# Attention in a hybrid decoder block: the values stand still as two column tiles, the transposed weights of four heads move past them

## The chip, the cores and the metric

One core of one Trainium2 chip runs the whole kernel in one launch. The metric is the device time of that core in microseconds (us), as the median of several executions. The core has a matmul engine (TensorE: PE in the profile, PEld for its weight loads), VectorE (DVE), ScalarE (ACT), GpSimd (POOL) and SyncE (SP), which here only issues DMAs. Each runs its own list of instructions in order, and semaphores tie the lists together.

## The reference, cut to what matters

The block computes sparse attention and a gated linear recurrence side by side, merges them, and ends with a feed-forward network. The part at hand is the attention over 1024 tokens with 8 heads of 64 features and 2 groups of keys and values (heads 0 to 3 read group 0, heads 4 to 7 group 1). A query sees the keys that an indexer chose; before this stage the choice is already written as a mask with the bias in it.

```python
s = jnp.einsum('bqgrd,bqkgd->bqgrk', qg, ksel).astype(jnp.float32) * attn_scale + bias
s = jnp.where(valid[:, :, None, None, :], s, -jnp.inf)
p = jax.nn.softmax(s, axis=-1).astype(vsel.dtype)
o = jnp.einsum('bqgrk,bqkgd->bqgrd', p, vsel)
y_attn = attn @ w_branch_attn[layer]
```

## The kernel before, in words

Everything is written out by hand: buffers are offsets in one arena, and each engine's order is the order of its code. The attention stage takes the query blocks of 128 tokens from the last to the first (`ORDER`, b = 7 to 0) and in each the 8 heads (`ITEMS`, 64 items of a block and a head). Block b has b + 1 key chunks of 128. Two heads are a pair, and a loop over j = 0 to 33 (`PAIRS` is 32) sets the order on each engine, so four pairs make a block: j = 0 to 3 is b = 7, j = 4 to 7 is b = 6, and so on.

A pair passes through these steps.

1. PE `scores(j)` (L1752): queries against keys for both heads, each head on its own 64 rows of the array, into `pp[1]` and `pp[2]`. For b of 4 and more it waits until DVE has read the pair before (`s_read`); for narrower blocks the tiles hold two pairs.
2. POOL `near` (L917) adds bias and mask. DVE `read_scores(i)` (L2202 far part, L2205 near part) adds mask and scores into `s_buf` and takes the row extreme.
3. ACT `softmax(i)` (L1284): exp with its row sum, into `p_buf` (two of them).
4. PE `turn(i)`, one pair later: transposes `p` chunk by chunk (helper `turn4`, L1464) into banks 6 and 7; ACT `unload(i)` (L1293) copies the first four chunks out, DVE `unload_rest(i)` (L2230) the others where b is 4 or more (`WIDE`, the first 32 items). Each waits for the copy before it.
5. PE `weigh(i)`, another pair later: the transposed weights stand still, 64 columns of values move, b + 1 products for each head (helper `whole`, L1458), so the result is by tokens.
6. After each block DVE `attn_norm` (L2212, L2213) scales by the reciprocal sums, PE `attn_out` transposes four tiles, ACT `attn_out` (L1298) rounds them to `attn_hi`, DVE `attn_rest` (L2220) forms the remainder `attn_lo`.

In the same loop DVE scales the recurrence's output (`rec_norm`, L2171, in j = 2 to 5). At the end PE transposes that output (`rec_turned`, 8 times), and after it the product with `w_branch_attn` and `w_branch_rec` begins (L518 to L520), with weights that SP loads into `raw` (L709).

Of the kernel before, what the change touches and what calls it, by code (L numbers as in the profile page):

```python
# [87 lines left out]
def build(nc, ctx, T):  # L88
# [71 lines left out]
    pT = [at(C0 + 1024 * i, NT, P) for i in range(4)]  # L160
    near = [at(G0 + 10240 + 256 * i, 256) for i in range(2)]
    attn_tok = at(G0 + 10752, 512)
# [78 lines left out]
    rinv = sb("rinv", [P, 8])  # L241
    far_max = sb("far_max", [P, 2])
# [77 lines left out]
    pick_ready = sem("pick_ready")  # L320
# [40 lines left out]
    at_full = sem("at_full")  # L361
# [137 lines left out]
    def raw_count(n):  # L499

        return 32 * (n // 4 + 1) if n < KD else 16 * (KD // 4) + 16 * (n // 4 + 1)
# [71 lines left out]
    def ff_raw(p, i=0):  # L573

        return i * 32 + (16 * (KD // 4) + 16 * (S_FF // 4 + p + 1))
# [36 lines left out]
    def _(sp):  # L612
# [91 lines left out]
        wbr = [T[n][0].rearrange("(k p) c -> p k c", p=P) for n in ("w_branch_attn", "w_branch_rec")]  # L704
        for m in range(KD):
            if m >= 4:
                raw_free(m)
            for r in range(2):
                sp.dma_start(raw[:, m % 4, 4 * P * r:4 * P * (r + 1)].rearrange("p (k c) -> p k c", c=P),  # L709
                             wbr[r][:, :, m * P:(m + 1) * P]).then_inc(raw_full[m % 4], 16)  # L710
# [282 lines left out]
    def _(act):  # L993
# [293 lines left out]
        def unload(i):  # L1287
            b, h = ITEMS[i]
            if i >= 4:
                act.wait_ge(pv_full, i - 3)  # L1290
            n = min(4, b + 1)
            act.wait_ge(pt_full, PT_GROUPS[i] + 1)
            act.activation(pT[i % 4][:, 0:n, :], bank[6 if i < WIDE else 6 + i % 2][:, 0:n * P].rearrange("p (c t) -> p c t", t=P),  # L1293
                           ACT.Copy).then_inc(pt_free, 1)

        def attn_out(b):
            act.wait_ge(at_full, b + 1)
            act.activation(attn_hi[:, :, ORDER[b] * P:(ORDER[b] + 1) * P], bank[b % 2].rearrange("p (c t) -> p c t", t=P), ACT.Copy).then_inc(attn_hi_ready, 1)  # L1298

        for j in range(PAIRS + 1):  # L1300
# [5 lines left out]
            if j == 1:  # L1306
                rec_root()
            if j >= 7 and j % 4 == 3:
# [3 lines left out]
        for n in range(2 * RH):  # L1312
# [138 lines left out]
    def _(pe):  # L1451
# [47 lines left out]
        pe.wait_ge(pick_ready, 1)  # L1499
# [270 lines left out]
        def weigh(i):  # L1770
            b, h = ITEMS[i]
            pe.wait_ge(pt_free, i + 1)
            if i < WIDE:
                pe.wait_ge(pt_free2, i + 1)
            turn_of = i // NH
            if h == 0 and turn_of >= 2:
                pe.wait_ge(attn_lo_ready, turn_of - 1)
            whole(bank[turn_of % 2][:, h * HD:(h + 1) * HD],
                    [(pT[i % 4][:, c, :], v_tok[:, c, (h // 4) * HD:(h // 4 + 1) * HD]) for c in range(b + 1)]).then_inc(pv_full, 1)

        def attn_out(b):
            pe.wait_ge(o_read, b + 1)
            turn4(bank[b % 2], [attn_tok[:, m * P:(m + 1) * P] for m in range(4)]).then_inc(at_full, 1)

        for j in range(PAIRS + 2):
            if j < PAIRS:
                scores(j)
            for e in range(2):
                if 1 <= j <= PAIRS:
                    turn(2 * (j - 1) + e)  # L1790
                if j >= 2:
                    weigh(2 * (j - 2) + e)
            if j >= 7 and j % 4 == 3:
                attn_out(j // 4 - 1)
            if j == PAIRS:
                for n in range(4):
                    rec_turned(n)
        for n in range(4, 2 * RH):
            rec_turned(n)
        attn_out(NT - 1)  # L1800
# [86 lines left out]
    def _(dve):  # L1887
# [14 lines left out]
        link(dve.memset(vrows[:, :], 1.0))  # L1902
        dve.wait_ge(cact_ready, 1)
# [6 lines left out]

        dve.wait_ge(ident_ready, 1)
        dve.tensor_reduce(pick[:, :], ident[:, 0:P:32], AX.X, ALU.add).then_inc(pick_ready, 1)
# [294 lines left out]

        def attn_norm(b):
            dve.wait_ge(pv_full, NH * (b + 1))
            if b:  # L2210
                dve.wait_ge(at_full, b)
# [288 lines left out]
```

## Time and profile before

| | |
|---|---|
| median of 3 runs | 1752.25 us (1749.62 to 1752.76) |
| profiled execution | 1748.6 us, span 1746.8 us, so 1.8 us lie around the span |
| PE busy | 1614.1 us, 92% of the span |
| DVE, ACT, POOL busy | 1024.0, 712.1, 512.0 us |
| attention stage | 656.25 to 815.01 us of the span |

The profile counts an engine as busy from an instruction's start to its modelled end. The matmuls of PE overlap, so the distance from one group's start to the next tells more than the sum of durations. One matmul of full-precision numbers shows as two records. "PEclk" is the granted share of TensorE's clock: 1.00 is 2.4 GHz and 0.50 is 1.2 GHz. A row of busy time by stretch holds the stretch, its length, the busy us of PE, PEld, DVE, ACT and POOL with their counts of instructions in brackets, then PEclk, the DMA share and GB/s. A row in order of time holds start, duration, engine, line, and in square brackets the idle time before it with what ended it.

### The profile page before, as it was taken

Reading aid. Unit: us, or ns where it says so; the run is one execution under the profiler, and the core shown is the slowest. Engines: PE = TensorE matmul, PEld = TensorE weight load, DVE = VectorE, ACT = ScalarE, POOL = GpSimd, SP = SyncE. Lnnn points to the kernel's source line nnn. Section 1 sums busy time; section 2 is a strip of 40 time slices with the busy share of each in tenths; the row PEclk is TensorE's granted clock in tenths of the full one; section 3 lists DMA queues with packets and bytes.
Section 4 is the critical chain, followed back from the end, with each engine's and each line's share of the span. In section 5 each row is a group of like instructions: output and inputs, shape, how many; then the busy total and the mean of one; then the engine's idle time right before and its main releaser. Section 6 shows DMA issues by size and latency. Waiting matters only on the chain.

```text
span 1746.8 us, 21924 instructions
## 1 busy us (share of the span) xinstructions
PE 1614.1 (92%) x7851; PEld 1307.4 (75%) x7851; DVE 1024.0 (59%) x1674; ACT 712.1 (41%) x1129; POOL 512.0 (29%) x381
## 2 busy tenths in 40 slices
PE   4997999999999998998989958999999998999996
PEld 3783477888888886887877746888888887887875
DVE  5677999754747477654434479555555554334343
ACT  5226513265665556564012344333433332222232
POOL 2310022243444522231001165455445443002002
PEclk9999999999999999998999978999999999999998
DMA  9561211221212232001452411223222224643441
GB/s 331 206 229 45 73 49 49 89 87 36 68 49 72 68 129 71 2 1 61 145 193 97 132 49 48 85 85 97 72 72 89 79 94 135 245 145 131 142 170 58
DMA packets 133806, 177.94 MB, mean 102 GB/s; under 512 B 9438, under 2 KB 91481, under 8 KB 133724
## 3 DMA queue, kind: packets, MB, share of 16 engines
q1 hardware_dynamic: 125082, 157.98, 27.7%
q10 hardware_dynamic: 8066, 16.78, 2.5%
q0 software_dynamic: 576, 2.10, 0.3%
q8 instruction: 50, 0.82, 0.2%
q14 instruction: 32, 0.26, 0.0%
HBM read 143.79 MB, written 32.52 MB: 101 GB/s over the span
## 4 chain that ended last, share of the span: by engine, by line
PE 70%; issue 15%; DVE 7%; ACT 4%; POOL 2%; DMA 1%; SPq 0%; POOLq 0%; DVEq 0%; ACTq 0%
PE pp L518 18%; PE pp L520 18%; PE pp L519 18%; PE pp L1458 6%; PE pp L1464 3%; PE pp L1643 3%; PE pp L1752 2%; DVE arena L2003 2%; DVE cb_lo L2346 1%; POOL x L923 1%; DVE h_part L2321 1%; PE pp L1633 0%; DVE wp_lo L2330 0%; DVE h_raw L1973 0%; ACT arena L1132 0%
## 5 line engine op out<-in xcount | busy, mean ns | idle before, releaser
L518 PE MATMUL pp<-cb_hi,wp_hi 128*128 128x512 f32 x616 | 243.2, 395 | 19.4 <-DVE cb_lo L2346 11.2
L519 PE MATMUL pp<-cb_lo,wp_hi 128*128 128x512 f32 x616 | 242.5, 394 | 0.0
L520 PE MATMUL pp<-cb_hi,wp_lo 128*128 128x512 f32 x616 | 242.2, 393 | 0.0
L934 POOL TENSOR_TENSOR wp_sum<-raw 128x512 f32<-128x512 f32 x110 | 147.8, 1351 | 203.8 <-PE pp L520 203.1
L2330 DVE TENSOR_TENSOR wp_lo<-wp_sum,wp_hi 128x512 fp32r<-128x512 f32 x110 | 96.8, 882 | 151.9 <-ACT wp_hi L1358 151.8
L830 POOL TENSOR_TENSOR e_lo<-arena,e_hi 128x1024 fp32r<-128x1024 f32 (+1 forms) x38 | 94.9, 2500 | 296.8 <-ACT e_hi L1017 296.8
L518 PE MATMUL pp<-hT_hi,e_hi 128*128 128x512 f32 x416 | 168.6, 405 | 7.3 <-POOL hT_lo L822 5.9
L2025 DVE TENSOR_SCALAR_CACHE_REDUCE arena<-arena,bound 128x384 bf16<-128x384 f32 (+2 forms) x192 | 169.5, 942 | 0.8
L519 PE MATMUL pp<-hT_lo,e_hi 128*128 128x512 f32 x416 | 164.4, 395 | 0.0
L520 PE MATMUL pp<-hT_hi,e_lo 128*128 128x512 f32 x416 | 164.4, 395 | 0.0
L518 PEld LDWEIGHTS pp<-cb_hi,wp_hi 128*128 128x128 f32 x616 | 117.4, 191 | 46.3 <-issue 21.8
L518 PE MATMUL pp<-w_hi,hid_hi 128*128 128x512 f32 x352 | 139.4, 396 | 13.4 <-DVE hid_lo L2275 9.7
L2419 DVE TENSOR_TENSOR w_lo<-raw,w_hi 128x1024 fp32r<-128x1024 f32 x44 | 56.1, 1275 | 149.7 <-ACT w_hi L1418 149.7
L1358 ACT ACTIVATE wp_hi<-wp_sum 128x512 fp32r<-128x512 f32 x110 | 69.5, 632 | 181.8 <-POOL wp_sum L934 181.8
L520 PE MATMUL pp<-w_hi,hid_lo 128*128 128x512 f32 x352 | 138.7, 394 | 0.0
L519 PE MATMUL pp<-w_lo,hid_hi 128*128 128x512 f32 x352 | 138.6, 394 | 0.0
L520 PEld LDWEIGHTS pp<-cb_hi,wp_lo 128*128 128x128 f32 x616 | 117.4, 191 | 24.8
L519 PEld LDWEIGHTS pp<-cb_lo,wp_hi 128*128 128x128 f32 x616 | 117.4, 191 | 24.2
L1418 ACT ACTIVATE w_hi<-raw 128x1024 fp32r<-128x1024 f32 x44 | 46.6, 1060 | 182.2 <-PE pp L520 182.2
L1458 PE MATMUL pp<-arena 128*128 128x64 f32 (+2 forms) x760 | 114.3, 299 | 2.0 <-DVE arena L1989 1.6
L1458 PEld LDWEIGHTS pp<-arena 128*128 128x128 f32 x760 | 96.3, 193 | 18.4 <-issue 16.2
L518 PEld LDWEIGHTS pp<-hT_hi,e_hi 128*128 128x128 f32 x416 | 79.1, 190 | 25.7 <-issue 7.0
(251 smaller groups left out, 3250.7 us busy)
## 6 DMA issues: line engine op xcount, KB each, us to landing
arena<-in_w_ada SPq DMA_DIRECT2D x48, 512.0 KB, 7.8
raw<-in_w_ffn_down SPq DMA_DIRECT2D x44, 512.0 KB, 3.5
arena<-in_w_in SPq DMA_DIRECT2D x33, 512.0 KB, 3.8
raw<-in_w_ffn_gate SPq DMA_DIRECT2D x22, 512.0 KB, 4.5
raw<-in_w_ffn_up SPq DMA_DIRECT2D x22, 512.0 KB, 5.1
hidden_t<-stage SPq DMA_DIRECT2D x22, 512.0 KB, 3.1
hid_in<-hidden_t SPq DMA_DIRECT2D x44, 256.0 KB, 3.7
gates_t<-arena ACTq DMA_DIRECT2D x32, 256.0 KB, 2.1
```

The lines of the kernel that those rows point to most:

```text
L518: nc.tensor.matmul(out, ah, bh, start=start and k == 0, stop=False)
L519: nc.tensor.matmul(out, ah, bl, start=False, stop=False)
L520: last = nc.tensor.matmul(out, al, bh, start=False, stop=stop and k == len(pairs) - 1)
L830: pool.tensor_tensor(lo, raw_tile, hi.bitcast(F32), ALU.subtract).then_inc(e_lo_ready, 1)
L934: pool.tensor_tensor(wp_sum[n % 4], ff_weight(m, a), ff_weight(m, b), op).then_inc(sum_ready, 1)
L1358: act.activation(wp_hi[n % 4][:, :], src, ACT.Copy).then_inc(hi_ready, 1)
L1458: last = pe.matmul(out, a, b, start=(k == 0), stop=(k == len(pairs) - 1))
L1464: last = pe.transpose(dst[:, c * P:(c + 1) * P], a, ident[:, :])
L1643: last = pe.matmul(bank[6 + u % 2][:, c * 64:(c + 1) * 64], z[:, c * P:(c + 1) * P], later[:, c, :, 1, :], start=True, stop=True)
L2025: dve.tensor_scalar(chosen[counts[0] % 2][:, 0:n], W[b], bound[:, j:j + 1].bitcast(F32), None, ALU.is_ge, ALU.add, accum_out=count[:, j:j ...
L2330: dve.tensor_tensor(wp_lo[n % 4][:, :], src, wp_hi[n % 4][:, :].bitcast(F32), ALU.subtract).then_inc(lo_ready, 1)
L2419: dve.tensor_tensor(w_lo[(u + 1) % 2][:, :], raw[:, u % 4, :], w_hi[(u + 1) % 2][:, :].bitcast(F32), ALU.subtract).then_inc(lo_ready, 1)
```

## The change

`weigh` no longer belongs to an item but to a block. The values of a chunk stand still, 64 columns for each group in its own half of the array's columns, and the transposed weights of the group's four heads move as 512 columns. For each chunk that makes two matmuls, one for each group. All 2(b + 1) of a block stand together in the row, behind `scores` of the second pair of the next block (`j % 4 == 1`). The result is by features: group g on partitions 64g to 64g + 63, heads beside each other.

The transposed weights of eight heads must therefore be kept: `pT_group` holds them for one block, and the copies of the next block (`unload`, `unload_rest`) wait for the block's `weigh`. `attn_scale` on DVE takes the reciprocals and spreads them over 512 columns (`rinv_wide`); PE `rinv_turned` turns these with four products against the identity; ACT `rinv_copy` takes them to SBUF; DVE `attn_norm` multiplies. The four closing transposes go. The rows of `w_branch_attn` come in another order, so SP issues three DMAs for each of the 8 weight tiles, not two. The reduction that makes `pick` moves forward in DVE's opening.

```diff
@@ -157,9 +157,12 @@
     p_buf = [at(G0 + 6144 + 1024 * i, SEQ) for i in range(2)]
-    pT = [at(C0 + 1024 * i, NT, P) for i in range(4)]
+    pT_group = [at(C0, 4, SEQ), at(G0, 4, SEQ)]
+    pT_last = at(E0 + 1024, NH, P)
     near = [at(G0 + 10240 + 256 * i, 256) for i in range(2)]
-    attn_tok = at(G0 + 10752, 512)
+    rinv_wide = at(G0 + 10752, 4, 2, HD)
+    rinv_rows = at(G0 + 11264, 512)
+    attn_raw = at(G0 + 13824, 512)
@@ -239,6 +242,10 @@
     rinv = sb("rinv", [P, 8])
+    def pT(b, h):
+        return pT_group[h // 4][:, h % 4, 0:P * (b + 1)].rearrange("p (c t) -> p c t", t=P) if b else pT_last[:, h:h + 1, :]
     far_max = sb("far_max", [P, 2])
@@ -498,7 +506,7 @@
-        return 32 * (n // 4 + 1) if n < KD else 16 * (KD // 4) + 16 * (n // 4 + 1)
+        return 48 * (n // 4 + 1) if n < KD else 32 * (KD // 4) + 16 * (n // 4 + 1)
@@ -701,13 +709,14 @@
         gv = gates_d.rearrange("(g m p) t -> p m g t", g=2, p=P)
-        wbr = [T[n][0].rearrange("(k p) c -> p k c", p=P) for n in ("w_branch_attn", "w_branch_rec")]
+        wbr = T["w_branch_rec"][0].rearrange("(k p) c -> p k c", p=P)
         for m in range(KD):
                 raw_free(m)
-            for r in range(2):
-                sp.dma_start(raw[:, m % 4, 4 * P * r:4 * P * (r + 1)].rearrange("p (k c) -> p k c", c=P),
-                             wbr[r][:, :, m * P:(m + 1) * P]).then_inc(raw_full[m % 4], 16)
+            for g in range(2):
+                rows = T["w_branch_attn"][0][4 * HD * g:4 * HD * (g + 1), m * P:(m + 1) * P].rearrange("(k p) c -> p k c", p=HD)
+                sp.dma_start(raw[HD * g:HD * (g + 1), m % 4, 0:4 * P].rearrange("p (k c) -> p k c", c=P), rows).then_inc(raw_full[m % 4], 16)
+            sp.dma_start(raw[:, m % 4, 4 * P:8 * P].rearrange("p (k c) -> p k c", c=P), wbr[:, :, m * P:(m + 1) * P]).then_inc(raw_full[m % 4], 16)
             if m == 3:
@@ -1286,16 +1295,24 @@
             b, h = ITEMS[i]
-            if i >= 4:
-                act.wait_ge(pv_full, i - 3)
+            if i >= NH:
+                act.wait_ge(pv_full, i // NH)
             n = min(4, b + 1)
             act.wait_ge(pt_full, PT_GROUPS[i] + 1)
-            act.activation(pT[i % 4][:, 0:n, :], bank[6 if i < WIDE else 6 + i % 2][:, 0:n * P].rearrange("p (c t) -> p c t", t=P),
+            act.activation(pT(b, h)[:, 0:n, :], bank[6 if i < WIDE else 6 + i % 2][:, 0:n * P].rearrange("p (c t) -> p c t", t=P),
                            ACT.Copy).then_inc(pt_free, 1)
+        def rinv_copy(b):
+            act.wait_ge(rows_full, b + 1)
+            if b:
+                act.wait_ge(o_read, b)
+            act.activation(rinv_rows, bank[(b + 1) % 2], ACT.Copy).then_inc(rows_copied, 1)
         def attn_out(b):
-            act.wait_ge(at_full, b + 1)
-            act.activation(attn_hi[:, :, ORDER[b] * P:(ORDER[b] + 1) * P], bank[b % 2].rearrange("p (c t) -> p c t", t=P), ACT.Copy).then_inc(attn_hi_ready, 1)
+            act.wait_ge(o_read, b + 1)
+            act.activation(attn_hi[:, :, ORDER[b] * P:(ORDER[b] + 1) * P], attn_raw.rearrange("p (c t) -> p c t", t=P), ACT.Copy).then_inc(attn_hi_ready, 1)
@@ -1305,11 +1322,16 @@
                 rec_root()
+            if j >= 6 and j % 4 == 2:
+                rinv_copy(j // 4 - 1)
             if j >= 7 and j % 4 == 3:
                 split_hi(act, j - PAIRS + 4)
-        for n in range(2 * RH):
+        for n in range(4):
+            turned_hi(n)
+        rinv_copy(NT - 1)
+        for n in range(4, 2 * RH):
             turned_hi(n)
@@ -1767,37 +1788,45 @@
-        def weigh(i):
-            b, h = ITEMS[i]
-            pe.wait_ge(pt_free, i + 1)
-            if i < WIDE:
-                pe.wait_ge(pt_free2, i + 1)
-            turn_of = i // NH
-            if h == 0 and turn_of >= 2:
-                pe.wait_ge(attn_lo_ready, turn_of - 1)
-            whole(bank[turn_of % 2][:, h * HD:(h + 1) * HD],
-                    [(pT[i % 4][:, c, :], v_tok[:, c, (h // 4) * HD:(h // 4 + 1) * HD]) for c in range(b + 1)]).then_inc(pv_full, 1)
-        def attn_out(b):
-            pe.wait_ge(o_read, b + 1)
-            turn4(bank[b % 2], [attn_tok[:, m * P:(m + 1) * P] for m in range(4)]).then_inc(at_full, 1)
+        def weigh(x):
+            b = ORDER[x]
+            pe.wait_ge(pt_free, NH * (x + 1))
+            if b >= 4:
+                pe.wait_ge(pt_free2, NH * (x + 1))
+            if x:
+                pe.wait_ge(rows_copied, x)
+            for c in range(b + 1):
+                for g in range(2):
+                    p = pT_group[g][:, :, c * P:(c + 1) * P] if b else pT_last[:, 4 * g:4 * g + 4, :]
+                    last = pe.matmul(bank[x % 2][HD * g:HD * (g + 1), :], v_tok[:, c, HD * g:HD * (g + 1)], p, start=(c == 0), stop=(c == b))
+            last.then_inc(pv_full, 1)
+        def rinv_turned(x):
+            pe.wait_ge(wide_ready, x + 1)
+            if x:
+                pe.wait_ge(o_read, x)
+            for k in range(4):
+                last = pe.matmul(bank[(x + 1) % 2][:, k * P:(k + 1) * P], rinv_wide[:, k].rearrange("p g d -> p (g d)"), ident[:, :], start=True, stop=True)
+            last.then_inc(rows_full, 1)
                 scores(j)
+            if j >= 5 and j % 4 == 1:
+                weigh(j // 4 - 1)
+            if j >= 6 and j % 4 == 2:
+                rinv_turned(j // 4 - 1)
             for e in range(2):
                     turn(2 * (j - 1) + e)
-                if j >= 2:
-                    weigh(2 * (j - 2) + e)
-            if j >= 7 and j % 4 == 3:
-                attn_out(j // 4 - 1)
             if j == PAIRS:
                     rec_turned(n)
+        rinv_turned(NT - 1)
         for n in range(4, 2 * RH):
             rec_turned(n)
-        attn_out(NT - 1)
         pe.wait_ge(attn_lo_ready, NT)
@@ -1900,6 +1929,8 @@
         link(dve.memset(vrows[:, :], 1.0))
+        dve.wait_ge(ident_ready, 1)
+        link(dve.tensor_reduce(pick[:, :], ident[:, 0:P:32], AX.X, ALU.add))
         dve.wait_ge(cact_ready, 1)
@@ -2205,29 +2233,37 @@
+        def attn_scale(b):
+            dve.wait_ge(p_ready, NH * (b + 1))
+            if b:
+                dve.wait_ge(rows_full, b)
+            link(dve.reciprocal(rinv[:, :], rsum[:, NH * (b % 2):NH * (b % 2) + NH]))
+            dve.tensor_copy(rinv_wide, rinv[:, :].rearrange("p (g k) -> p k g", g=2).unsqueeze(3).broadcast_to([P, 4, 2, HD])).then_inc(wide_ready, 1)
         def attn_norm(b):
-            dve.wait_ge(pv_full, NH * (b + 1))
+            dve.wait_ge(pv_full, b + 1)
+            dve.wait_ge(rows_copied, b + 1)
             if b:
-                dve.wait_ge(at_full, b)
-            link(dve.reciprocal(rinv[:, :], rsum[:, NH * (b % 2):NH * (b % 2) + NH]))
-            dve.tensor_tensor(attn_tok.rearrange("p (h c) -> p h c", c=HD), bank[b % 2].rearrange("p (h c) -> p h c", c=HD),
-                              rinv[:, :].unsqueeze(2).broadcast_to([P, NH, HD]), ALU.mult).then_inc(o_read, 1)
+                dve.wait_ge(attn_lo_ready, b)
+            dve.tensor_tensor(attn_raw, bank[b % 2], rinv_rows, ALU.mult).then_inc(o_read, 1)
             cols = slice(ORDER[b] * P, (ORDER[b] + 1) * P)
-            dve.tensor_tensor(attn_lo[:, :, cols], bank[b % 2].rearrange("p (c t) -> p c t", t=P), attn_hi[:, :, cols].bitcast(F32),
+            dve.tensor_tensor(attn_lo[:, :, cols], attn_raw.rearrange("p (c t) -> p c t", t=P), attn_hi[:, :, cols].bitcast(F32),
                               ALU.subtract).then_inc(attn_lo_ready, 1)
             n = b - 3
-            if i >= 4:
-                dve.wait_ge(pv_full, i - 3)
+            if i >= NH:
+                dve.wait_ge(pv_full, i // NH)
             dve.wait_ge(pt_full, PT_GROUPS[i] + 2)
-            dve.tensor_copy(pT[i % 4][:, 4:4 + n, :], bank[7][:, 0:n * P].rearrange("p (c t) -> p c t", t=P)).then_inc(pt_free2, 1)
+            dve.tensor_copy(pT(b, h)[:, 4:4 + n, :], bank[7][:, 0:n * P].rearrange("p (c t) -> p c t", t=P)).then_inc(pt_free2, 1)
@@ -2245,8 +2281,10 @@
                 split_lo(dve, j - PAIRS + 4)
-            if j >= 6 and j % 4 == 2:
-                attn_norm((j - 6) // 4)
+            if j >= 4 and j % 4 == 0:
+                attn_scale(j // 4 - 1)
+            if j >= 7 and j % 4 == 3:
+                attn_norm(j // 4 - 1)
             if j >= 8 and j % 4 == 0:
```

The first place is PE's row at the second pair of b = 6 (j = 5). Before, from `scores(5)` on: L1752 are scores, L1464 transposes of the weights, L1458 the values' products.

```order
L1752 MATMUL pp<-arena 128x512 [waits s_read]
L1752 MATMUL pp<-arena 128x512
L1752 MATMUL pp<-arena 128x384 x2
L1464 MATMUL pp<-ident,arena 128x128 [waits pt_free,p_ready]
L1464 MATMUL pp<-ident,arena 128x128 x3
L1464 MATMUL pp<-ident,arena 128x128 [waits pt_free2]
L1464 MATMUL pp<-ident,arena 128x128 x2
L1458 MATMUL pp<-arena 128x64 [waits pt_free2,pt_free]
L1458 MATMUL pp<-arena 128x64 x7
```

The same place of the changed kernel: L1773 are scores, L1802 the values' products of the whole block b = 7, L1486 transposes, L1811 the reciprocals' turning.

```order
L1773 MATMUL pp<-arena 128x512 [waits s_read]
L1773 MATMUL pp<-arena 128x512
L1773 MATMUL pp<-arena 128x384 x2
L1802 MATMUL pp<-arena 64x512 [waits pt_free2,pt_free]
L1802 MATMUL pp<-arena 64x512 x15
L1486 MATMUL pp<-ident,arena 128x128 [waits pt_free,p_ready]
L1486 MATMUL pp<-ident,arena 128x128 x3
L1486 MATMUL pp<-ident,arena 128x128 [waits pt_free2]
L1486 MATMUL pp<-ident,arena 128x128 x2
```

Sixteen products of 512 columns now stand between the scores and the transposes of one pair, and none follows the transposes of the others.

The second place is DVE's row in the same iteration of the changed kernel: L2230 and L2233 read the scores, L2266 is `unload_rest`.

```order
L2230 ISA arena,far_max<-pp,arena 128x640 [waits p_ready,near_ready,s_full]
L2230 ISA far_max 128x1
L2233 ISA arena,nmax<-pp,arena,far_max 128x256 [waits far_done]
L2233 ISA nmax 128x1
L2266 COPY arena<-pp 128x384 [waits pt_full,pv_full]
L2230 ISA arena,far_max<-pp,arena 128x640 [waits p_ready,near_ready,s_full]
L2230 ISA far_max 128x1
L2233 ISA arena,nmax<-pp,arena,far_max 128x256 [waits far_done]
L2233 ISA nmax 128x1
```

This order is the same as before, but the copy's `pt_full` now comes from a transpose that stands behind the sixteen products, and the read of the pair's second head stands behind the copy.

## Rows read from the trace of the kernel before

**Rows 1.** Busy time by block, b = 7 to b = 0 with the close.

```profile
656.25:683.23 26.98, 22.47 (x145) 15.79 (x145) 18.50 (x52) 20.12 (x42) 6.59 (x10) 0.94 0.35 96
683.23:710.42 27.19, 27.19 (x215) 22.76 (x214) 20.83 (x63) 13.40 (x24) 5.85 (x8) 1.00 0.01 2
710.42:734.10 23.68, 23.68 (x192) 20.10 (x191) 13.87 (x43) 13.14 (x25) 5.83 (x8) 1.00 0.01 1
734.10:754.27 20.17, 20.17 (x167) 17.44 (x167) 11.74 (x43) 11.83 (x25) 5.86 (x8) 1.00 0.00 1
754.27:770.90 16.63, 16.63 (x127) 13.23 (x126) 8.94 (x37) 10.77 (x25) 5.85 (x8) 1.00 0.01 3
770.90:784.03 13.13, 13.13 (x103) 10.58 (x103) 7.40 (x35) 9.17 (x26) 5.84 (x8) 1.00 0.00 0
784.03:793.64 9.61, 9.61 (x80) 7.91 (x79) 4.52 (x19) 7.27 (x26) 5.12 (x8) 1.00 0.01 2
793.64:815.01 21.37, 14.47 (x101) 12.51 (x101) 13.27 (x33) 14.39 (x41) 2.60 (x6) 0.84 0.11 33
```

**Rows 2.** Instructions by time in block b = 6: start, duration, engine, idle before.

```profile
692.82 1.90 PE L1458 MATMUL pp<-arena 128*128 128x64 f32 x16
694.56 0.93 PE L1464 MATMUL pp<-ident,arena 128*128 128x128 f32 x7
695.33 1.90 PE L1458 MATMUL pp<-arena 128*128 128x64 f32 x16
...
695.60 0.56 DVE L2230 COPY arena<-pp 128x384 f32<-128x384 f32 x1 [0.40 <-PE pp L1464]
...
697.16 1.77 PE L1752 MATMUL pp<-arena 64*128 64x512 f32 x8
...
698.86 0.98 PE L1464 MATMUL pp<-ident,arena 128*128 128x128 f32 x7
```

**Rows 3.** Groups of instructions of one shape in the stage: busy, mean ns.

```profile
L1458 PE MATMUL pp<-arena 128*128 128x64 f32 x576 | 72.0, 271 | 0.0
L1458 PEld LDWEIGHTS pp<-arena 128*128 128x128 f32 x576 | 70.4, 194 | 0.0
L2202 DVE CUSTOM_DVE_ANT_0 arena<-pp,arena 128x640 f32<-128x640 f32 x8 | 6.6, 820 | 3.6 <-PE pp L1752 3.6
```

**Rows 4.** Instructions by time, column tiles of 32 early in the kernel.

```profile
50.34 3.64 PE L1481 MATMUL pp<-arena,c_wide 128*32 128x512 f32 x32
53.91 1.95 PE L1488 MATMUL pp<-pick,arena 128*128 128x1 f32 x16
```

**Rows 5.** Chain that ended last, 128x128 products just before the stage.

```profile
652.17 3.35 PE pp L1458 x30
```

**Rows 6.** Instructions by time, the third pair of b = 7 (j = 2).

```profile
668.65 1.99 PE L1752 MATMUL pp<-arena 64*128 64x512 f32 x8 [0.84 <-DVE nmax L2205]
...
670.64 0.96 DVE L2202 CUSTOM_DVE_ANT_0 arena<-pp,arena 128x768 f32<-128x768 f32 x1 [1.53 <-PE pp L1752]
...
672.05 0.69 DVE L2230 COPY arena<-pp 128x512 f32<-128x512 f32 x1
672.65 0.95 DVE L2202 CUSTOM_DVE_ANT_0 arena<-pp,arena 128x768 f32<-128x768 f32 x1
...
674.05 0.08 DVE L2205 DVE_READ_ACCUMULATOR2_ANT nmax<- 128x1 f32 x1
```

**Rows 7.** Instructions of ACT by time in block b = 3.

```profile
766.02 0.60 ACT L1293 ACTIVATE arena<-pp 128x512 f32<-128x512 f32 x1
766.51 0.71 ACT L1284 ACTIVATE arena<-arena,nmax 128x512 f32<-128x512 f32 x1
```

**Rows 8.** Busy time in stretches of 4 us; columns as in rows 1.

```profile
168.00:172.00 4.00, 2.92 (x18) 1.29 (x16) 3.64 (x4) 2.66 (x4) 0.00 (x0) 1.00 0.00 0
800.00:804.00 4.00, 1.94 (x14) 1.57 (x13) 2.87 (x10) 2.58 (x11) 0.87 (x2) 0.65 0.01 2
804.00:808.00 4.00, 4.00 (x22) 4.00 (x22) 0.83 (x4) 2.69 (x9) 0.00 (x0) 0.50 0.02 6
```

More of the change, by code:

```diff
@@ L319, in build @@
     col_full = sem("col_full")
-    pick_ready = sem("pick_ready")
     turned_act = sem("turned_act")
@@ L360, in build @@
     o_read = sem("o_read")
-    at_full = sem("at_full")
+    wide_ready = sem("wide_ready")
+    rows_full = sem("rows_full")
+    rows_copied = sem("rows_copied")
     attn_hi_ready = sem("attn_hi_ready")
@@ L573, in ff_raw @@
     def ff_raw(p, i=0):
-        return i * 32 + (16 * (KD // 4) + 16 * (S_FF // 4 + p + 1))
+        return i * 32 + (32 * (KD // 4) + 16 * (S_FF // 4 + p + 1))
     def ff_weight(m, part):
@@ L1498, in _ @@
         pe.wait_ge(vcol_ready, 1)
-        pe.wait_ge(pick_ready, 1)
         ada_parts(0)
@@ L1909, in _ @@
         dve.tensor_tensor(lb_e[:, RH:2 * RH], lb1, lb[:, :], ALU.subtract).then_inc(lb_ready, 1)
-        dve.wait_ge(ident_ready, 1)
-        dve.tensor_reduce(pick[:, :], ident[:, 0:P:32], AX.X, ALU.add).then_inc(pick_ready, 1)
         def turned(g):
```

## Prediction

> **What bounds the kernel now.** I read the page first: PE is busy for 92% of the span, so work removed from it is worth looking at. Then I cut the attention stage into its blocks [rows 1]. In the six blocks from 683.23 to 793.64 us PE shows no idle time, while DVE is busy for 47 to 77% and ACT for 49 to 76%. So PE sets the pace there. In the first block and in the last with its close it waits (22.47 of 26.98 us busy, 14.47 of 21.37).
>
> Third, the order in time inside a block [rows 2]. A pair of b = 6 takes 1.70 us of scores (697.16 to 698.86), then for each head some 0.8 us of transposes (694.56 to 695.33) and 1.74 us of values' products (692.82 to 694.56). The products fill what would otherwise be waiting: while PE works on them, DVE reads the scores, ACT exponentiates, and the next transposes come free.
>
> **What goes.** The old products are 576 records, two for each of 288 matmuls [rows 3]. Sixteen records take 1.74 us from start to next start [rows 2], so 0.109 us each and 62.8 us in all. The closing transposes are 32, at 0.109 us each 3.5 us (seven take 0.77 us).
>
> **What comes.** For each of 36 chunks, two matmuls of 512 columns side by side. The nearest row is that of the column tiles of 32 [rows 4]: 32 records, 16 matmuls of 512 columns, four tiles wide, take 3.57 us to the next start, or 0.85 us for a round in which all tiles work at once. With tiles of 64 two work at once, and I take the same 0.85 us a chunk: 30.7 us. If they didn't overlap it would be 1.71 us a chunk, 61.4 us. I take the overlap, because the scores, two tiles wide in the other direction, also show it: four matmuls in 1.70 us where 896 columns would alone take 1.49 us twice over [rows 2]. The reciprocals' turning is four 128x128 products; 30 records took 3.35 us [rows 5], so 0.89 us for each block, 7.1 us in all. PE's work so falls by some 28 us. That is not the gain, since the work is moved as well as made shorter.
>
> The Trainium skill ("TensorE: Matmul & The Clock Gate", section "Measured speedup vs the span model" and what stands ahead of it) speaks against the cheap price: it says that weight loads overlap running matmuls only when the row group differs, and column tiles share theirs. By that the 144 loads, at 0.19 us a load [rows 3], would add up to 27 us if each showed in full. The row disagrees: its 32 loads fit into the 3.57 us with the moving columns. I follow the row.
>
> **The pair without its filler.** The trace shows what a pair costs when no product stands behind the transposes. At j = 2 [rows 6] scores start at 668.65, DVE begins to read at 670.64, copies the upper chunks at 672.05, reads the second head from 672.65, and is done at 674.13; the next scores could start 0.15 us later, 5.63 us after the first. PE's own transposes fit inside. `scores` waits for exactly this read, so it is the floor of a plain pair for wide blocks. A block further it shrinks by 0.21 us of scores (128 columns; 0.85 us for 512) and 0.13 us for each of three DVE steps (0.95 for 768 columns in rows 6, 0.82 for 640 in rows 3): 5.03 us for b = 6, 4.43 for b = 5, 3.83 for b = 4. Before, the average pair took 6.80, 5.92 and 5.04 us [rows 1].
>
> **The pair with the burst.** At j % 4 == 1 the products of the last block stand between scores and transposes. DVE reads the first head meanwhile, then stands at `unload_rest`, whose transposes are behind the products; the second read stands behind that, the next scores behind the second read, and ACT's exponentials behind both. So nothing but one read and one exponential hides the burst. For b = 6: scores 1.70, eight chunks 6.82 and 0.17 for the change of tile shape, transposes 0.82 (0.77 and my 0.05 for the change of shape), then 0.27 until the copy starts (695.33 to 695.60 in rows 2), copy 0.47, second read 1.35, 0.15 to the next scores: 11.75 us. For b = 5 it is 10.3, for b = 4 8.9.
>
> **The pair after it** carries `rinv_turned` ahead of its transposes: 1.70 + 1.06 + 0.82 + 0.27 + 0.47 + 1.35 + 0.15 = 5.8 us, 0.8 over the plain pair.
>
> **The sum by block**, against rows 1:
>
> b = 7: the first two pairs are as before (12.4 us to the scores at 668.65), then 5.63, then some 7.0, where DVE's eight scalings of `rec_norm` and ACT's table loads still hold the line (my estimate: 0.8 and 0.6 over a plain pair). 25.0 against 26.98, -2.0 us.
> b = 6: 3 x 5.03 + 11.75 + 0.8, and 1.0 for the scalings and `attn_scale` that push its first pair: 28.7 against 27.19, +1.5.
> b = 5: 3 x 4.43 + 10.3 + 0.8 = 24.4 against 23.68, +0.7.
> b = 4: 3 x 3.83 + 8.9 + 0.8 = 21.2 against 20.17, +1.0.
> b = 3: no copy by DVE and two pairs of scores in flight, so ACT is the floor: an unload every 0.49 us and an exponential of 0.71 [rows 7], 1.2 us for each of 8 heads, two 512-column copies (`rinv_copy` and `attn_out`, 0.5 each of spacing), the burst of five chunks 4.4, and 0.5 of handovers: 15.6 against 16.63, -1.0.
> b = 2: 8 x 1.0 + 1.0 + 3.6 + 0.5, and 0.95 because in narrow blocks PE reaches the burst before the last head's transposes (0.44), their way to ACT (0.3) and the copy are through: 14.1 against 13.13, +1.0.
> b = 1: 8 x 0.8 + 1.0 + 2.7 + 0.5 + 0.95 = 11.6 against 9.61, +2.0.
> b = 0 and the close: the burst of b = 1 (1.9) with its wait (0.95), and two turnings of reciprocals (2.1) with their way over DVE, PE, ACT and DVE again, against the small products, the transposes and waits they replace (2.5): +2.4.
>
> Together +5.6 us on the profiled execution's 1748.6, so 1754.2. The median lay 3.65 above the profiled time; I put the same on top: about 1758 us.
>
> **Priced at nothing.** The reciprocals spread over 512 columns cost DVE some 0.7 us [rows 6], as a copy of 512 columns does, in place of a multiplication of that size; plain pairs leave DVE idle during scores, and without that cover it is 0.7 us a block. The eight extra DMA issues of SP run while PE has ten microseconds for each weight tile. The moved reduction waits for a semaphore that was up long before. The keeping of eight heads' weights adds no further wait: the copies of block b - 1 begin at j = 5, where their transposes stand behind the same burst anyway.
>
> **The rivals.**
> 1. *The array's work decides* (0.14, the other side). For it: PE is busy without a gap in six blocks [rows 1]. Then the stage loses up to 28 us, 1724 us. The Trainium skill ("TensorEngine Tiling (Array Packing)", section "Performance Considerations") lists this very exchange for a moving side of 64 columns, with up to twice the speed; the halving of 62.8 to 30.7 us agrees with that, and by it alone the kernel would be at 1724 us. Against it: the plain pair's 5.63 us is a chain through DVE, whatever PE does. The point from which it decides: if more than 9 of the burst's 30.7 us are hidden behind reads and exponentials beyond what I took, the time falls by 3.5 us or more.
> 2. *A wash* (0.20): the handovers are 0.1 us shorter than I take in some 25 pairs, and the narrow blocks wait less. Then +5.6 shrinks to between +3 and -3 us, 1750 to 1755 us.
> 3. *The clock falls too* (0.10). The stage shows full clock with PE busy for 2.92 of 4 us [rows 8], but after a stretch with 1.94 of 4 it stood at 0.50, 1.2 GHz. The new narrow pairs leave PE idle for about half of the time. If blocks 3 to 0 ran at 1.2 GHz, PE's 20 us or so there would double and half of that would be exposed: +8 more, 1766 us.
> 4. *The tiles don't overlap, or their loads show* (0.05): another 27 to 31 us on the chain, 1785 to 1789 us.
>
> My forecast has 0.51. What a measurement of this kernel can tell from no change is about 0.2%, 3.5 us. Slower takes the forecast, less a little of its lower end, rival 3 and rival 4: 0.65. Same takes rival 2 with that lower end: 0.21. The range runs from 1750, the lower end of the wash, to 1766, the clock's case.
>
> **What would show each step.** Scores of j = 5 and j = 6 should start 11 to 12 us apart, those of plain pairs of b = 6 about 5.0. The products' records should fill 6.8 us for eight chunks, and twice that in rival 4. PE's idle time in the blocks should be put down to DVE's `nmax` and copies and to ACT, and DVE's own wait to PE's transposes. If the scores of j = 6 start earlier than the second read allows, or plain pairs of b = 6 fall well under 5 us, the prediction is wrong.

## The result and the profile after

The changed kernel takes 1756.78 us in the median of 20 runs (1752.71 to 1761.31), the kernel before 1751.68 (20 runs, 1747.07 to 1754.9). The ratio is 1.0032 with a 95% interval from 1.0024 to 1.0040: slower by 4 to 7 us. The forecast was 1758 us, 5.6 us more than before. The profiled execution has a span of 1755.5 us, and PE is busy for 1598.0 us of it, 16 us less than before. That is less than the 28 us that the working takes off the array, because busy time counts a matmul to its modelled end: seven transposes show 0.93 us though the next group starts 0.77 us after them [rows 2]. Wherever PE waits, this end counts as busy, and in the stage it now waits 51 times, before 8 times; at some 0.2 us each that is some 8 us (an estimate).

The same cut into blocks as [rows 1], b = 7 to b = 0 with the close; columns as there.

```profile
659.15:683.41 24.26, 16.31 (x81) 8.57 (x81) 16.82 (x48) 18.90 (x41) 5.86 (x9) 0.93 0.44 100
683.41:712.33 28.92, 24.60 (x130) 12.91 (x130) 21.52 (x67) 13.96 (x26) 5.85 (x8) 0.94 0.00 1
712.33:736.43 24.10, 20.17 (x119) 10.94 (x119) 14.17 (x45) 13.35 (x27) 5.86 (x8) 1.00 0.00 1
736.43:757.27 20.84, 17.56 (x107) 9.77 (x107) 12.30 (x45) 12.10 (x27) 5.84 (x8) 1.00 0.00 1
757.27:772.89 15.62, 14.36 (x79) 7.10 (x79) 9.13 (x38) 9.89 (x24) 5.71 (x8) 1.00 0.01 2
772.89:786.66 13.77, 11.99 (x68) 5.94 (x67) 8.44 (x37) 9.55 (x27) 5.64 (x9) 1.00 0.00 0
786.66:797.86 11.20, 9.42 (x56) 4.78 (x55) 5.83 (x21) 7.85 (x27) 5.81 (x9) 1.00 0.01 1
797.86:821.42 23.56, 16.13 (x90) 10.24 (x89) 15.24 (x38) 16.26 (x48) 3.09 (x7) 0.84 0.07 22
```

PE now waits in every block, 4.3 us of 28.92 at b = 6, where [rows 1] shows none. Its busy time in the stage is 130.5 us against 147.4, and the stage is longer all the same: 162.27 us against 158.76. Of this, 0.5 us goes with a lower clock: in the first pair of b = 6 (683.41 to 689.88, 6.47 us) the granted clock was 0.74, where the kernel before had 1.00 in the whole block. The same pair of a kernel with the same order there took 5.94 us at full clock (`one_turned`, below), and the three pairs behind it take 22.45 us in both.

The groups of the new instructions follow; mean ns stands behind the busy time. Busy time and means run to the modelled ends. What the next group waits for is the distance of starts, and by that the prices were near: 7.02 us for eight chunks below, 1.0 for the turning (1.06 with its change of shape in the forecast).

```profile
L1802 PE MATMUL pp<-arena 128*64 128x512 f32 x144 | 34.0, 619 | 1.8 <-ACT arena L1302 1.8
L1802 PEld LDWEIGHTS pp<-arena 128*64 128x64 f32 x144 | 9.9, 141 | 21.5 <-issue 17.7 <-ACT arena L1302 3.7
L1811 PE MATMUL pp<-ident,arena 128*128 128x128 f32 x64 | 9.3, 288 | 0.0
L2242 DVE COPY arena<-rinv 128x512 f32<-128x512 f32 x8 | 4.7, 588 | 0.3
```

The pair with the burst in block b = 6, in order of time (start, duration, idle time before in brackets):

```profile
689.88 1.77 PE L1773 MATMUL pp<-arena 64*128 64x512 f32 x8 [0.61 <-DVE nmax L2233]
...
691.59 7.09 PE L1802 MATMUL pp<-arena 128*64 128x512 f32 x32
...
694.38 0.08 DVE L2233 DVE_READ_ACCUMULATOR2_ANT nmax<- 128x1 f32 x1
...
698.61 0.98 PE L1486 MATMUL pp<-ident,arena 128*128 128x128 f32 x7
699.36 0.60 ACT L1302 ACTIVATE arena<-pp 128x512 f32<-128x512 f32 x1 [8.36 <-PE pp L1486]
699.69 0.56 DVE L2266 COPY arena<-pp 128x384 f32<-128x384 f32 x1 [5.23 <-PE pp L1486]
...
700.17 0.81 DVE L2230 CUSTOM_DVE_ANT_0 arena<-pp,arena 128x640 f32<-128x640 f32 x1
...
701.44 0.08 DVE L2233 DVE_READ_ACCUMULATOR2_ANT nmax<- 128x1 f32 x1
...
701.57 1.77 PE L1773 MATMUL pp<-arena 64*128 64x512 f32 x8 [0.52 <-DVE nmax L2233]
```

This is the chain of the forecast, step for step. The 32 records of sixteen products run from 691.59 to 698.61. DVE is done with the first head at 694.46 and then stands idle for 5.23 us, until the transposes behind the products give it the copy at 699.69. The second read follows the copy, and the next scores the second read. ACT stands idle for 8.36 us. From scores to scores it is 11.69 us; 11.75 was forecast.

### The profile page after: what moved, and what is told of

Read it like the earlier page. It is cut to its first block, busy times and chain, and to the rows that moved or that the text cites. A ratio compares the mean times of both kernels' runs of the same rounds, so it can differ in the third digit from the quotient of the medians.

```text
span 1755.5 us, 21135 instructions
## 1 busy us (share of the span) xinstructions
PE 1598.0 (91%) x7451; PEld 1256.2 (72%) x7451; DVE 1028.2 (59%) x1682; ACT 713.9 (41%) x1137; POOL 512.2 (29%) x381
## 4 chain that ended last, share of the span: by engine, by line
PE 66%; issue 16%; DVE 9%; ACT 5%; POOL 2%; DMA 1%; SPq 0%; POOLq 0%; DVEq 0%; ACTq 0%
PE pp L526 18%; PE pp L528 18%; PE pp L527 18%; PE pp L1664 3%; PE pp L1480 2%; DVE arena L2031 2%; PE pp L1802 2%; PE pp L1773 2%; PE pp L1486 1%; DVE arena L2230 1%; DVE cb_lo L2384 1%; POOL x L932 1%; DVE h_part L2359 1%; ACT arena L1293 1%; PE pp L1503 1%
## 5 line engine op out<-in xcount | busy, mean ns | idle before, releaser
L1486 PE MATMUL pp<-ident,arena 128*128 128x128 f32 x432 | 65.8, 294 | 34.0 <-DVE arena L1954 10.6
L1486 PEld LDWEIGHTS pp<-ident,arena 128*128 128x128 f32 x432 | 50.8, 149 | 59.1 <-issue 39.3
```

What stands on the lines that cost most here:

```text
L1486: last = pe.transpose(dst[:, c * P:(c + 1) * P], a, ident[:, :])
```

## The experiments

Below, "theory 1" is the forecast's: the chain of scores, reads and copies sets the pace, and the products stand exposed in it. Where a pair's length is given, it runs from the start of its scores to the start of the next. Whole-kernel times are compared with 1756.78 us for the changed kernel where nothing else is said, the stage's with 162.27 us. One thing has to be kept apart: the second pair of the stage took 5.64 us in some profiles and 7.1 to 8.0 in others, since PE's clock stood at half there, in the kernel before as in the changed one (7.26 and 7.09 us). The first pair of b = 6 took 5.93 or 5.94 us in some and 6.42 to 6.54 in others for the same reason. By the names of the runs below, the changed kernel, `two_and_two`, `halves`, `quarters` and `quarters_late_turn` have both; `half_chunks`, `one_turned`, `group_by_group`, `read_first` and `thirds` have neither, so their stages are 2.0 us shorter than the changed kernel's by the clock alone. The kernels were also measured at different times, with medians of the kernel before from 1751.7 to 1753.3 us; where a ratio to it is given, that is the safer measure.

**Half the chunks.**

```diff
-            for c in range(b + 1):
+            for c in range((b + 2) // 2):
...
-                    last = pe.matmul(..., start=(c == 0), stop=(c == b))
+                    last = pe.matmul(..., start=(c == 0), stop=(c == (b + 2) // 2 - 1))
```

> The changed kernel with only the first half of each block's chunks multiplied (20 of 36 rounds of two products; the result lacks the rest). Theory 1, the chain through the reads sets the pace and the products stand exposed in it: each round of 0.85 us left out comes off the time, 16 rounds, so 13 us less than the changed kernel in the stage, of which the pair with the products behind the scores shows nearly all; plain pairs stay at 5.0 us for b = 6. Rival, the products are hidden behind reads and exponentials for a third or more, and the loss has another cause: at most 9 us less.

The time is 1742.73 us (1741.81 to 1743.49), 14.0 less, ratio to the kernel before 0.9953 (0.9934 to 0.9973). Scores and products in block b = 6 of this kernel:

```profile
686.55 1.77 PE L1773 MATMUL pp<-arena 64*128 64x512 f32 x8 [0.61 <-DVE nmax L2233]
688.26 3.65 PE L1802 MATMUL pp<-arena 128*64 128x512 f32 x16
694.81 1.77 PE L1773 MATMUL pp<-arena 64*128 64x512 f32 x8 [0.52 <-DVE nmax L2233]
700.62 1.77 PE L1773 MATMUL pp<-arena 64*128 64x512 f32 x8 [0.71 <-DVE nmax L2233]
```

The pair with the products takes 8.26 us and not 11.69: 3.43 less for four rounds, 0.86 each. The others are as they were (5.81 and 4.95 us). The stage takes 147.39 us, 14.9 less; without the 2.0 us of the clock that is 12.9, or 15 of the 16 rounds (the last block shows none). So nearly every microsecond of products is a microsecond of the stage; the rival, a third of them hidden, is out.

**The kernel before without most of its products.**

```diff
-                    [... for c in range(b + 1)]).then_inc(pv_full, 1)
+                    [... for c in range(1)]).then_inc(pv_full, 1)
```

> The kernel before with one chunk multiplied for each head and not b + 1 (64 of 288 products, the result lacks the rest). It removes about 49 us of array work. Theory 1: the chain of scores, two reads and a copy shows as the floor, 5.0 us a pair at b = 6, and the stage falls by only 25 to 32 us, with the array idle for 35 us and more. Rival, the array's work decides: the stage falls by 40 us or more.

The time is 1725.81 us against 1752.26, ratio 0.9857 (0.9831 to 0.9883). Its blocks b = 6 to 4, columns as in [rows 1]:

```profile
684.91:707.91 23.00, 18.76 (x110) 12.18 (x110) 21.79 (x67) 13.39 (x25) 5.83 (x8) 0.93 0.00 1
707.91:725.46 17.55, 14.80 (x103) 10.59 (x103) 13.69 (x44) 13.06 (x26) 5.88 (x9) 1.00 0.01 2
725.46:740.85 15.39, 13.09 (x95) 9.71 (x95) 11.71 (x44) 11.84 (x26) 6.14 (x9) 1.00 0.01 1
```

The stage takes 130.91 us, 28 less, though 49 us of array work are gone. The last pair of b = 6 takes 4.95 us, to the hundredth what it takes in the changed kernel. So this is the floor that the loop of scores and reads gives, with or without products; 5.03 was forecast. PE shows 24.9 us idle in the stage, not the 35 expected. In this order of the loop cheaper products can bring about these 28 us and hardly more: one of the b + 1 products of a head is still in, and the second pair had 0.7 us more of slow clock than before (7.96 against 7.26).

**The turning of the reciprocals.**

```diff
-            for k in range(4):
+            for k in range(1):
```

> The changed kernel with one of the four products that turn the reciprocals (three quarters of the reciprocals are left out, the copy stays). Theory 1: these products stand in the chain of the pair after the burst, so 0.67 us come off for each of seven or eight blocks, 3 to 5 us less than the changed kernel. Rival, they are hidden behind DVE's read: nothing changes.

The time is 1751.16 us (ratio to the kernel before 0.9996, 0.9984 to 1.0008), 5.6 less than the changed kernel. The stage takes 156.89 us, 5.4 less, and 2.0 of the difference are the clock in the two pairs named above, so 3.4 us come from the edit, 0.64 to 0.68 in each of the blocks b = 5 to 1. That is within the 3 to 5 expected. The pair that holds the turning falls from 5.02 to 4.36 us at b = 5 and from 4.43 to 3.76 at b = 4, 0.66 and 0.67. At b = 6 it stays at 5.80, since there DVE's `rec_norm` holds the line. So the turning is exposed as forecast from b = 5 on, and at b = 6 it is hidden.

**One group after the other, and two chunks at a time.**

```diff
-            for c in range(b + 1):
-                for g in range(2):
+            for g in range(2):
+                for c in range(b + 1):
```

> The changed kernel with all chunks of group 0 first and then all of group 1, the same products. If two column tiles work side by side only when their products alternate in the row, the eight chunks of b = 7 take 13.6 us and not 6.8, and the whole is up to 30 us slower than the changed kernel. If each tile had its own row of waiting products, the order would change nothing. I expect the first, 27 to 31 us.

It is 1774.96 us, ratio to the kernel before 1.0138 (1.0106 to 1.0169), 18 us over the changed kernel and not the 27 to 31 expected. The stage takes 178.46 us, 16.2 more, or 18.2 at the same clock. The pair with the burst takes 16.89 us at b = 6, 5.2 more and not 6.8. The weight loads of the burst in this kernel:

```profile
693.30 0.14 PEld L1802 LDWEIGHTS pp<-arena 128*64 128x64 f32 x1 [0.29 <-issue]
693.73 0.20 PEld L1802 LDWEIGHTS pp<-arena 128*64 128x64 f32 x3 [0.29 <-issue]
694.15 0.20 PEld L1802 LDWEIGHTS pp<-arena 128*64 128x64 f32 x2 [0.23 <-issue]
694.58 0.20 PEld L1802 LDWEIGHTS pp<-arena 128*64 128x64 f32 x2 [0.23 <-issue]
695.07 0.14 PEld L1802 LDWEIGHTS pp<-arena 128*64 128x64 f32 x1 [0.29 <-issue]
```

One load every 0.43 us is one tile at work; around the change from group 0 to group 1 two go at a time for three steps. So both tiles work together only for a few records about the change. A second order asks how few.

```diff
-            for c in range(b + 1):
-                for g in range(2):
+            for c, g in [(c, g) for c0 in range(0, b + 1, 2) for g in range(2) for c in range(c0, min(c0 + 2, b + 1))]:
```

> The changed kernel with two chunks of group 0, then two of group 1, and so on. When one group came after the other (16 products), the eight chunks took 12.2 us, 1.6 less than without any overlap and 5.2 more than alternating: the array works on both tiles only around the change. If PE takes its products strictly in order, with some four records in flight, each change buys 1.6 us again: with two chunks of a group together (four records, 1.7 us) there are seven changes in b = 7, and the pair with the burst takes 12 to 14 us, nearer to the 11.7 of the alternating order than to 16.9. If only direct neighbours can overlap, it takes 14.5 us or more.

In that kernel's block b = 6:

```profile
691.25 1.77 PE L1773 MATMUL pp<-arena 64*128 64x512 f32 x8 [0.61 <-DVE nmax L2233]
692.96 7.14 PE L1802 MATMUL pp<-arena 128*64 128x512 f32 x32
...
703.00 1.77 PE L1773 MATMUL pp<-arena 64*128 64x512 f32 x8 [0.52 <-DVE nmax L2233]
```

11.75 us, 0.06 more than strictly alternating and a little under the 12 to 14 expected. The single run gave 1757.13 us. Two products of one tile in a row (four records) don't part the tiles, eight do.

**Both reads first.**

```diff
+            late = j >= 5 and j % 4 == 1 and 2 * j <= WIDE
...
-                if j and 2 * j <= WIDE:
+                if j and 2 * j <= WIDE and not late:
                     unload_rest(2 * (j - 1) + e)
+            if late:
+                unload_rest(2 * (j - 1))
+                unload_rest(2 * (j - 1) + 1)
```

> The changed kernel, but in the pair with the burst DVE reads the scores of both heads before it copies the upper chunks (wide blocks alone, three pairs), so the second read is done while the products run and no longer stands between the copy and the next scores. By my account of the chain 1.35 us of read and 0.47 of copy leave it; but PE's second transposes wait for ACT's copy there and for DVE, so only 0.5 to 1 us a block come off the pair, and the pairs after it find ACT late: 0.3 to 2 us less in the stage, not to be told from no change in the time.

1755.99 us (1753.31 to 1758.42), ratio to the kernel before 1.0022 (1.0013 to 1.0031), not told apart from the changed kernel. The pair with the burst falls to 11.11 us at b = 6, from 11.69, and to 9.92 from 10.25 at b = 5. The second read leaves the chain, and PE's wait for ACT's copy takes its place. The stage takes 160.32 us, 1.95 less than the changed kernel's, all of which the clock accounts for: blocks b = 6 to 4 give 0.9 us, and the last block with the close takes that back (24.49 against 23.56). Reordering the readers hardly helps while the products stand in a lump.

**The products spread.** The kernels below keep heads 0 to 3 of every other block in spare space, so that the copies of the next block need not wait for all products, and put the products behind transposes.

```diff
+        if b and h < 4 and ORDER.index(b) % 2:
+            return pT_spare[:, h // 2, h % 2, 0:P * (b + 1)].rearrange("p (c t) -> p c t", t=P)
...
-            if j >= 5 and j % 4 == 1:
-                weigh(j // 4 - 1)
...
+            if j >= 5 and j % 4 in (1, 2):
+                weigh(j // 4 - 1, j % 4 - 1)
```

> The changed kernel with the products of a block in two halves, behind the transposes of its second and its third following pair, so that DVE can read the scores of a pair without waiting for all of them (heads 0 to 3 have a second buffer in every other block for this). Same work. Theory 1: what counts is where the products stand; each half fills 1.5 to 2 us of waiting, and the stage gets 2 to 4 us shorter than the changed kernel's. Rival, the loss comes from the products' own cost or from the reciprocals' way: no change.

The halves take 1754.66 us, ratio to the kernel before 1.0019 (1.0008 to 1.0029); the stage 159.18, 3.1 less. The two pairs of b = 6 take 9.18 and 8.55 us, where lump and turning took 11.69 and 5.81: 17.7 us against 17.5, so nothing is won there. Blocks 6 to 4 together are 0.2 us shorter, 3 to 1 are 1.4, and the last with its close 1.5. The waits of 1.5 to 2 us that each half was to fill in a wide block were not filled.

In the quarters, `weigh(j // 4 - 1, 2 * (j % 4 - 1) + e)` stands behind the transposes of each head e.

> As the halves, in four parts, one behind the transposes of each head of those two pairs, where PE waits for ACT's copy anyway. Theory 1: 5 to 7 us shorter than the changed kernel, within 2 us of the kernel before or faster by up to 3. Rival: no change, some 5 us slower than the kernel before.

1751.44 us, 5.3 less, ratio to the kernel before 0.9994 (0.9985 to 1.0003): as fast as that. The stage takes 157.79 us, 4.5 less. The two pairs take 7.46 and 8.20 us, 1.8 less than in the changed kernel. Blocks 6 to 4 are 4.5 us shorter, while the second pair's clock costs 0.9 more (7.96 against 7.09). Here the placement shows in the wide blocks.

In the thirds, the parts are a half and two quarters, and the turning stands earlier.

> Spare buffer as in the halves; half of the products behind the second pair's transposes, a quarter behind the transposes of each head of the third pair, and the turning of the reciprocals between the transposes of the second pair's heads. The array has the same work in these two pairs as in the quarters, so theory 1 expects the time of the quarters within 1.5 us; PE's waits for ACT are filled in both.

1749.58 us, ratio 0.9978 (0.9966 to 0.9989); the stage 153.61 us. That is 4 us less than the quarters' stage, of which 2.3 lie in the second pair's clock (5.63 against 7.96 us) and 0.6 in that of the first pair of b = 6 (5.94 against 6.54). The 1.3 left are within the 1.5 expected.

Last, the quarters with the turning in the fourth pair. The diff is against the quarters and cut; ACT's `rinv_copy` moves to the fourth pair too, and DVE's `attn_norm` and the rounding behind it come one and two pairs later. `softmax` now waits for `wide_ready`, the point at which DVE has read the row sums, and no longer for `attn_norm`.

```diff
-            if j >= 6 and j % 4 == 2:
-                rinv_turned(j // 4 - 1)
...
+                if j >= 7 and j % 4 == 3 and e == 0:
+                    rinv_turned(j // 4 - 1)
...
-                act.wait_ge(o_read, (i - 16) // NH + 1)
+                act.wait_ge(wide_ready, (i - 16) // NH + 1)
```

> As the quarters, with the turning of the reciprocals moved from the third following pair, which is full to the brim in the quarters' profile (8.2 us at b = 6, of it 1.0 for these products), to the fourth, between the transposes of its two heads, where PE waits 0.5 us for ACT and later 0.7 for DVE; the scaling and rounding on DVE and ACT follow one and two pairs later. Theory 1: about 0.7 us off each of six blocks, 3 to 5 us less than the quarters in the stage, and so 2 to 5 us faster than the kernel before. Rival, the fourth pair gets longer by what the third loses: no change.

1746.96 us (1741.77 to 1750.68), ratio to the kernel before 0.9962 (0.9948 to 0.9975): faster than both, and by a little more than the 2 to 5 us expected: 6.4 us under the kernel before, which had 1753.34 when measured beside it. PE in block b = 6:

```profile
688.17 1.77 PE L1777 MATMUL pp<-arena 64*128 64x512 f32 x8 [0.61 <-DVE nmax L2242]
689.88 0.99 PE L1490 MATMUL pp<-ident,arena 128*128 128x128 f32 x7
690.80 1.94 PE L1810 MATMUL pp<-arena 128*64 128x512 f32 x8
692.66 1.16 PE L1490 MATMUL pp<-ident,arena 128*128 128x128 f32 x7
693.76 1.94 PE L1810 MATMUL pp<-arena 128*64 128x512 f32 x8
695.62 1.77 PE L1777 MATMUL pp<-arena 64*128 64x512 f32 x8
...
702.89 1.77 PE L1777 MATMUL pp<-arena 64*128 64x512 f32 x8
...
705.42 1.06 PE L1820 MATMUL pp<-ident,arena 128*128 128x128 f32 x8
...
707.85 1.56 PE L1777 MATMUL pp<-arena 64*128 64x512 f32 x8 [0.61 <-DVE nmax L2242]
```

The pairs that hold products take 7.45 and 7.27 us without a gap that the profile shows on PE, and the fourth pair, now with the turning (705.42), is at 4.96 us what it was without it: there it is hidden. The stage takes 152.56 us, 9.7 less than the changed kernel's, at the same work and with the same slow pairs (7.15 and 6.42 us). The spare buffer was not run by itself, with the lump left where it was; in the changed kernel the copies stand behind the lump in the row anyway.

## Why the prediction was right, step by step

**The price of the products** held: 7.0 us for eight chunks with the change of shape, forecast 6.82 and 0.17. The two tiles of 64 columns work side by side, as the row of tiles of 32 promised [rows 4]. The Trainium skill's rule against it ("TensorE: Matmul & The Clock Gate", section "The mechanism", on what overlaps) is that loads overlap running matmuls only when the row group differs. The loads of this burst share the row group and are hidden: 0.43 us from one pair of loads (0.14 us each) to the next, and sixteen such steps make 6.9 of the 7.02 us.

```profile
692.07 0.14 PEld L1802 LDWEIGHTS pp<-arena 128*64 128x64 f32 x2 [0.29 <-issue]
692.50 0.14 PEld L1802 LDWEIGHTS pp<-arena 128*64 128x64 f32 x2 [0.28 <-issue]
```

**The plain pair** held: 4.95 us at b = 6, 4.35 at b = 5 and 3.74 at b = 4, forecast 5.03, 4.43 and 3.83. The kernel before without its products shows the same lengths where DVE has nothing else, so the chain and not the array gives them.

**The pair with the burst** held: 11.69, 10.25 and 8.81 us, forecast 11.75, 10.3 and 8.9.

**The pair after it** came out at 5.81 us at b = 6, forecast 5.8, but not by the forecast's path, and that is luck. The forecast put the turning on the chain. There DVE's eight scalings stand ahead of the next read, in the changed kernel:

```profile
701.91 2.41 DVE L2199 SCALAR_TENSOR_TENSOR arena<-arena,rstd 128x128 f32<-128x128 f32 x8
704.24 0.81 DVE L2230 CUSTOM_DVE_ANT_0 arena<-pp,arena 128x640 f32<-128x640 f32 x1
```

With three quarters of the turning left out the pair took 5.80 us, and 5.80 in the kernel before with most products left out, where nothing is turned. The forecast had the scalings in the first pair of the block alone. At b = 5 and 4 the pair took 5.02 and 4.43 us, 0.67 and 0.69 over the plain pair, where 0.8 was forecast; there the turning is what counts.

**The sum by block** against the forecast in brackets: 24.26 (25.0), 28.92 (28.7), 24.10 (24.4), 20.84 (21.2), 15.62 (15.6), 13.77 (14.1), 11.20 (11.6), and 23.56 (23.8) with the close. Each step is off by less than 0.8 us, and all but two to the same side, so the stage grew by 3.5 us and not by 5.6. At b = 6 the 0.2 us too much hide 0.5 us of slow clock in the first pair, which the forecast did not have. The largest miss, at b = 7, is mostly the fourth pair: 6.50 us, where 7.0 had been estimated. The copy of the reciprocals took DVE 0.59 us, not 0.7.

**What lies outside the stage** had been priced at nothing, and the time of the whole grew by 5.1 us between the medians, 1.6 more than the stage. So it is in part luck that the whole came within 0.5 us of the forecast growth: the stage gave 2.1 us less than forecast, and 1.6 came from where nothing had been forecast. The profiles don't settle this rest. The first matmul of the projections started at 41.8 to 42.1 us in six of the twelve profiled kernels, at 44.3 to 45.6 in the other six, the changed kernel at 45.55; half of the ten kernels with the changed opening are in the early group, and `before_one_chunk`, with the old opening, is in the late one at 45.27, so the moved reduction is not the cause. What follows the stage took 931.3 to 935.3 us in these profiles, with 931.8 before and 934.1 after, and four others with the changed close lie below 932.4. Part of it is the clock: from the start of the branch product at 821.42 us its matmuls ran at half clock for some 6 us, before for some 3, and the variants had anything from 0 to 6. Whether the change makes that likelier is open.

**The rivals.** The array's work doesn't decide: with half of the products gone they still came off one by one. The wash came in part: plain pairs were 0.08 or 0.09 us shorter than forecast, near the 0.1 of that rival, and this is some of the 2.1 us that the stage fell short; but the whole is clear of no change. The clock did not fall in the narrow blocks (granted share 1.00 for b = 5 to 1), though PE was idle for 8 to 16% of them. In the last block it was 0.84 in both kernels. It did fall in the first pair of b = 6, a wide block, where the kernel before stayed at full clock; that cost 0.5 us. The tiles overlap. The Trainium skill's advice for a moving side of 64 columns ("TensorEngine Tiling (Array Packing)", section "Performance Considerations") is borne out for the array: 62.8 us of products became 30.7, with some 0.2 us a block for the change of shape on top (7.02, 6.16, 5.30 and 4.44 us for eight to five chunks). The "up to twice" that the prediction names stands in that page's section "Theoretical Speedup". What it doesn't speak of is where the shorter products stand.

So the loss is one of placement. Before, 62.8 us of products were dealt out evenly and filled waits, and at b = 6 about 2 us of each pair stuck out over the floor of 5 us. After, 30.7 us stand in lumps before which every other engine runs dry. Dealt out again, with the same instructions, they make the kernel faster than before.

## What to carry to other kernels

When PE is busy all the time, first measure the loop with that work left out: here it gave about 28 us as the most that cheaper products could bring, and a pair of 5 us as the length under which nothing counts. Then ask of a fused product which waits its pieces used to fill: one product for eight heads saves half of the array's time and takes away seven of eight places to hide it. If a fused product must stand in one place for the sake of a buffer, a second buffer for half of the data can be enough to cut it up again.

## What the runs showed of the hardware

Two column tiles work at the same time as long as their products come near each other in PE's row. Alternating, sixteen products of 512 columns took 7.0 us; two and two, 7.07; eight and eight, 12.2. In the last case the tiles overlapped for about 1.6 us around the change, three or four records of 0.43 us.
